# Joining neighbouring buffers: FFN weights in 2 MB blocks with 16 KB rows instead of 1 MB with 8 KB

## The chip, the cores and the metric

The kernel runs as one program on all 8 cores of a Trainium2 chip. Each core computes 64 of the 512 tokens in full; the cores exchange nothing, and each of them reads all weights from the chip's memory. The time is that of the slowest core, in microseconds on the device.

## What is computed

One layer over x (512 tokens, width 2048, all in float32), with 256 memory tokens:

```python
u = rms_norm(h, norm_mix);  p = u @ w_in
o_fox = forgetting_attention(...)          # 6 heads
o_gdn = gated_deltanet(...)                # 6 heads, chunks of 64 tokens
o_mem = memory_attention(...)              # 4 heads
h = h + concat(o_fox, o_gdn, o_mem) @ w_out        # 2048 x 2048
gate, up = split(rms_norm(h, norm_ffn) @ w_gate_up)  # 2048 x 11264
h = h + (silu(gate) * up) @ w_down                   # 5632 x 2048
```

## The kernel before

**Stages.** Weights are cut into units. 128 units of w_in and w_mem_kv (16 groups of 8) feed the heads; then come 32 units of w_out (512 KB each, 128 partitions of 4 KB), then 264 units of the FFN, in the order of `ffn_plan`: the 16 gate-and-up units of chunk 0, then for each of the 11 chunks of 512 hidden columns the 16 units of the next chunk and the 8 down units of this one. TensorE takes a unit in `mm_unit` (lines 632 to 638): it waits until the unit's block has landed, multiplies (line 637), and counts `unit_done` up.

**Blocks and places.** SyncE loads blocks. A block of the projection is one or two small units (512 KB, 4 KB rows). From w_out on a block is two units, 1 MB, a row of 8 KB on each of the 128 partitions: 16 blocks of w_out and 132 of the FFN, 148 in all. I count them as output block 0 to 147. They go to 22 places of 1 MB (`PLACES`, lines 161 to 164): 8 early ones (extra0, extra1, spare, own0, own1, ring1, own2, split2), 13 freed ones (big0 to big7 in the memory of the normed tokens, ring0, split0, split1, part0, part1), and one late one, part2. `place_of` (line 167) gives the first 21 output blocks the early and freed places in order, and then starts again at extra0, so that part2 comes for the first time as output block 42; from there every place comes again after 22 blocks. Output blocks 0 to 15 hold w_out; output block 20 is in part1 and output block 21 in extra0.

**Order of the loads.** All of them are issued by SyncE, in one queue, in the order of the blocks (`load`, lines 562 to 597; the loops at 603 to 608). The early ones are slipped in among the projection's blocks. `load` waits first until the place is free. For a place used before that is `unit_done` of the last unit in it (line 593). For a first use it is a condition of its own: the big places wait for units of the last projection group (line 574), and part2 waits for `gdn_mixed` to reach 3 (line 590), which is when VectorE has multiplied out the last of the three pairs of DeltaNet heads (line 1558), since the memory of part2 holds tiles of that computation. Whatever stands behind a waiting load in the queue waits with it.

**Around the change.** The last DeltaNet pair is a chain of small operations on TensorE, ScalarE and VectorE. Between its steps TensorE does the output projection, `out_unit` (line 939). Units 28 to 31 need the last pair, so they come after line 1558. Then h is normed, and the FFN begins. At the end SyncE stores the two halves of the output (line 614).

Of the kernel before, what the change touches and what calls it, by code (L numbers as in the profile page):

```python
# [28 lines left out]
P = 128  # L29
# [16 lines left out]
KD = D_MODEL // P  # L46
# [28 lines left out]
N_OWN = len(OWN_COLS)  # L75
# [9 lines left out]
SLOT = 1024  # L85
SCRATCH = 256
UPG = KD // 2
VPG = 2 * UPG
OUT_UNIT0 = N_GROUPS * UPG
# [17 lines left out]
N_CHUNKS = FF // 512  # L107
# [30 lines left out]
N_UNITS = FFN_UNIT0 + len(FFN)  # L138
# [13 lines left out]


BLOCKS = [[u] for u in range(N_OWN * UPG)]
BLOCKS += [[u, u + 1] for u in range(N_OWN * UPG, N_UNITS, 2)]
N_PROJ = sum(b[0] < OUT_UNIT0 for b in BLOCKS)

# [1 line left out]
EARLY_PLACES = ["extra0", "extra1", "spare", "own0", "own1", "ring1", "own2", "split2"]  # L161
FREED_PLACES = [*(f"big{i}" for i in range(RAW_BIG)), "ring0", "split0", "split1", "part0", "part1"]
LATE_PLACES = ["part2"]
PLACES = EARLY_PLACES + FREED_PLACES + LATE_PLACES


def place_of(i):

    first = len(EARLY_PLACES) + len(FREED_PLACES)
    return PLACES[i] if i < first else (EARLY_PLACES + FREED_PLACES + LATE_PLACES)[(i - first) % len(PLACES)]  # L170


PLACE = {}

N_WIDE = N_OWN * UPG
assert N_WIDE % RAW == 0 and N_PROJ % 2 == 0
_last = {"ring0": N_PROJ - 1, "ring1": N_WIDE - 1}
for _i in range(len(BLOCKS) - N_PROJ):
    _p = place_of(_i)
    PLACE[N_PROJ + _i] = _p, _last.get(_p, -1)  # L180
    _last[_p] = N_PROJ + _i
EARLY_AT = [40, 46, 52, 60, 68, 93, 97, 101]
assert len(EARLY_AT) == len(EARLY_PLACES)
BLOCK_OF = {u: i for i, b in enumerate(BLOCKS) for u in b}
# [52 lines left out]
def build(nc, x, mem, w_proj, w_out, w_gate_up, w_down, const, gate_mats, par, mask, keep, carry, gate_rows, out):  # L237
    ctx = ExitStack()
    with ctx:
        at = [1024 + SCRATCH]  # L240

        def place(name, cols, dt=F32, offset=None):

            if offset is None:
                offset = at[0]
                at[0] += -(-4 * cols // 32) * 32
            return nc.alloc_sbuf_tensor_at(name, [P, cols], dt, offset=offset)
# [5 lines left out]
        big_raw = place("big_raw", RAW_BIG * 2 * SLOT, F32, x_at)  # L253
        assert RAW_BIG * 2 * SLOT <= 2 * KD * SEQ
        w_raw = place("w_raw", RAW * SLOT)
        extra_raw = place("extra_raw", 2 * 2 * SLOT)
# [3 lines left out]
        split_raw = place("split_raw", 3 * 2 * SLOT, F32, split_at)  # L260
# [8 lines left out]
        out_raw = place("out_raw", 4 * SLOT, F32, m_at)  # L269
# [14 lines left out]
        res_t = place("tokens", TT * D_MODEL)  # L284
# [162 lines left out]
        places = {f"big{i}": two(big_raw, i // 2 + RAW_BIG // 2 * (i % 2)) for i in range(RAW_BIG)}  # L447
# [3 lines left out]
        for i in range(3):  # L451
            places |= {f"split{i}": two(split_raw, i), f"part{i}": two(res_t, i)}

        sems = {}

        def sem(name):
            if name not in sems:
                sems[name] = ctx.enter_context(nc.semaphore(name))
            return sems[name]

        raw_ready = [sem(f"raw_ready{i}") for i in range(RAW)]
        place_ready = {p: sem(f"{p}_ready") if p[:-1] != "ring" else raw_ready[2 * int(p[-1])] for p in PLACES}
        hi_done, lo_done, unit_done = sem("hi_done"), sem("lo_done"), sem("unit_done")

        def block_slot(b):

            if b < N_PROJ:
                ring = RAW if b < N_WIDE else 2
# [5 lines left out]
        def block_source(b):  # L474
            if b < N_PROJ:
                return w_proj[b]
            i = b - N_PROJ
            if i < KD:
                return w_out[i]
            what, c, k, *hf = FFN[BLOCKS[b][0] - FFN_UNIT0]  # L480
            return w_gate_up[c, k // 2] if what == "gu" else w_down[c, hf[0], k // 2]

        block_count = {}
        block_at = []
# [76 lines left out]
        def _(sp):  # L561
            def load(b):
# [31 lines left out]
                elif before >= 0:  # L594

                    sp.wait_ge(lo_done, BLOCKS[before][-1] + 1)
                sp.dma_start(dst, block_source(b)).then_inc(ready, 16)

            x_v = x.rearrange("(t p) c -> p t c", p=P)
# [1213 lines left out]
```

## Time and profile before

| | us |
|---|---|
| median of 3 runs | 951.19 (950.23 to 966.3) |
| the profiled execution | 943.61 |
| its span, slowest core | 941.8 |
| TensorE busy | 802.6 (85%) |
| DMA queue of SyncE | 216.55 MB, 69.6% of the 16 engines' span |

The span is the time from the first to the last instruction of the slowest core. The profile gives each engine's busy time, the granted clock of TensorE, and the busy share of the core's 16 DMA engines with what they moved. A load shows twice: when SyncE issued it, and how long after that it had landed.

### The profile page before, as it was taken

The page shows a single profiled execution, that of the slowest core. Times are in us where ns is not written, and L with a number is a line of the kernel's source. Part 1 is how long each engine was busy: PE and PEld are TensorE (multiplying, and loading weights), DVE is VectorE, ACT ScalarE, POOL GpSimd, SP SyncE. Part 2 cuts the span into 40 slices and gives each one's busy share as a digit, 9 for nine tenths or more (in the row PEclk, how much of TensorE's full clock was granted, in tenths as well). Part 3 has the DMA queues.
Part 4 walks back from the last instruction along what each step waited for, and adds up shares of the span by engine and source line. Part 5 has one row for each costly group of instructions (what it writes and reads, how often), then busy time and mean ns, then how long its engine had stood idle before and what let it go on. Part 6 is the DMA issues. An engine that isn't in the chain of part 4 may idle for free.

```text
span 941.8 us, 12034 instructions; the slowest of 8 cores (936.3 to 941.8 us)
## 1 busy us (share of the span) xinstructions
PE 802.6 (85%) x5044; PEld 508.9 (54%) x5044; DVE 324.8 (34%) x555; ACT 270.6 (29%) x459; POOL 57.0 (6%) x85
## 2 busy tenths in 40 slices
PE   2998899999999999999999888999676666666656
PEld 1778899888777888777776453333111111111111
DVE  3666866468454567353464512000000000000000
ACT  5754557455354355233333201100000000000000
POOL 0320000001110001110100200000000000000000
PEclk9997999999999999999999959999999999999999
DMA  9635578665434341323429999999999999999996
GB/s 285 211 114 146 171 225 258 198 199 174 136 97 139 117 143 46 113 55 114 140 76 307 346 344 325 330 343 349 339 334 345 342 339 340 342 346 333 344 343 228
DMA packets 40966, 223.11 MB, mean 237 GB/s; under 512 B 5467, under 2 KB 5723, under 8 KB 21201
## 3 DMA queue, kind: packets, MB, share of 16 engines
q1 hardware_dynamic: 37760, 216.55, 69.6%
q10 hardware_dynamic: 3153, 5.80, 2.0%
q8 instruction: 40, 0.66, 0.3%
q14 instruction: 13, 0.11, 0.0%
HBM read 221.77 MB, written 0.56 MB: 236 GB/s over the span
## 4 chain that ended last, share of the span: by engine, by line
PE 55%; DMA 34%; DVE 8%; ACT 2%; issue 1%; SPq 0%; ACTq 0%; DVEq 0%
PE psum L624 11%; DMA w_raw<-in_w_down 11%; PE psum L625 9%; PE psum L626 9%; PE psum L637 9%; DMA w_raw<-in_w_gate_up 7%; DMA out_raw<-in_w_gate_up 4%; DMA big_raw<-in_w_gate_up 3%; DMA split_raw<-in_w_gate_up 3%; DMA own_raw<-in_w_down 3%; PE psum L896 2%; DMA tokens<-in_x 2%; PE psum L880 1%; PE psum L643 1%; PE psum L642 1%
## 5 line engine op out<-in xcount | busy, mean ns | idle before, releaser
L624 PE MATMUL psum<-x_hi,w_hi 128*128 128x512 f32 x384 | 160.1, 417 | 0.6 <-ACT work L1092 0.6
L625 PE MATMUL psum<-x_lo,w_hi 128*128 128x512 f32 x384 | 151.0, 393 | 0.0
L1043 ACT ACTIVATE w_hi<-w_raw 128x1024 fp32r<-128x1024 f32 (+1 forms) x128 | 118.0, 923 | 101.2 <-PE psum L643 40.5
L1353 DVE TENSOR_TENSOR w_lo<-w_raw,w_hi 128x1024 fp32r<-128x1024 f32 x88 | 108.0, 1229 | 47.2 <-ACT w_hi L1043 47.1
L1655 DVE TENSOR_TENSOR act_prod<-psum,work 128x256 f32<-128x256 f32 x11 | 4.7, 425 | 321.7 <-ACT work L1333 321.7
L626 PE MATMUL psum<-x_hi,w_lo 128*128 128x512 f32 x224 | 88.4, 394 | 0.0
L1328 ACT ACTIVATE work<-psum,small 128x512 f32<-128x512 f32 x11 | 7.6, 688 | 269.2 <-PE psum L637 269.2
L624 PEld LDWEIGHTS psum<-x_hi,w_hi 128*128 128x128 f32 x384 | 72.7, 189 | 19.5 <-issue 5.2
L625 PEld LDWEIGHTS psum<-x_lo,w_hi 128*128 128x128 f32 x384 | 72.9, 190 | 11.2
L637 PE MATMUL psum<-big_raw,work 128*64 128x512 f32 x232 | 54.7, 601 | 23.2 <-DMA big_raw<-in_w_gate_up 23.2
L626 PE MATMUL psum<-x_hi,w_hi 128*128 128x512 f32 x160 | 62.6, 392 | 0.0
L637 PEld LDWEIGHTS psum<-big_raw,work 128*64 128x64 f32 x232 | 15.0, 136 | 62.3 <-DMA big_raw<-in_w_gate_up 36.9
L626 PEld LDWEIGHTS psum<-x_hi,w_lo 128*128 128x128 f32 x224 | 42.5, 190 | 9.7
L637 PE MATMUL psum<-big_raw,act_prod 128*64 128x512 f32 x152 | 36.5, 601 | 11.1 <-DMA big_raw<-in_w_down 11.1
L637 PE MATMUL psum<-tokens,work 128*64 128x512 f32 x136 | 33.3, 616 | 13.1 <-DMA tokens<-in_w_gate_up 13.1
L624 PE MATMUL psum<-um_hi,w_hi 128*128 128x256 f32 x128 | 39.4, 308 | 3.7 <-DVE w_lo L1353 2.7
L625 PE MATMUL psum<-um_lo,w_hi 128*128 128x256 f32 x128 | 37.2, 291 | 0.0
L626 PE MATMUL psum<-um_hi,w_lo 128*128 128x256 f32 x128 | 37.1, 290 | 0.0
L1353 DVE TENSOR_TENSOR w_hi<-w_raw,w_hi 128x512 fp32r<-128x512 f32 x40 | 28.3, 708 | 21.7 <-ACT w_hi L1043 21.7
L643 PE MATMUL psum<-w_lo,x_own 128*128 128x256 f32 x128 | 33.7, 285 | 0.0
L626 PEld LDWEIGHTS psum<-x_hi,w_hi 128*128 128x128 f32 x160 | 30.0, 188 | 6.7
L642 PE MATMUL psum<-w_hi,x_own 128*128 128x256 f32 x128 | 33.5, 283 | 0.0
(297 smaller groups left out, 1132.5 us busy)
## 6 DMA issues: line engine op xcount, KB each, us to landing
w_raw<-in_w_proj SPq DMA_DIRECT2D x108, 512.0 KB, 3.9
big_raw<-in_w_gate_up SPq DMA_DIRECT2D x29, 1024.0 KB, 32.9
big_raw<-in_w_down SPq DMA_DIRECT2D x19, 1024.0 KB, 33.4
tokens<-in_w_gate_up SPq DMA_DIRECT2D x17, 1024.0 KB, 33.4
split_raw<-in_w_gate_up SPq DMA_DIRECT2D x12, 1024.0 KB, 31.1
extra_raw<-in_w_gate_up SPq DMA_DIRECT2D x10, 1024.0 KB, 33.5
big_raw<-in_w_out SPq DMA_DIRECT2D x8, 1024.0 KB, 12.1
w_raw<-in_w_gate_up SPq DMA_DIRECT2D x8, 1024.0 KB, 32.1
```

Source lines behind the costliest of these rows:

```text
L624: mm(dst, ahi, bhi, start=first, stop=False)
L625: mm(dst, ahi, blo, start=False, stop=False)
L626: return mm(dst, alo, bhi, start=False, stop=last)
L637: ins = mm(acc[OWN * q:OWN * q + OWN, :], own, raw_unit(u)[:, 512 * q:512 * q + 512], start=first, stop=last)
L642: mm(dst, own, hi, start=first, stop=False)
L643: return mm(dst, own, lo, start=False, stop=last)
L880: last = mm(y_ps[s, 64 * c:64 * c + 64], coup[s, (l - 1) % 2, c], inv[s, 0, c], start=True, stop=True)
L896: last = mm(xy, yb[s, c], part(inv[s, 1, c], l, False), start=True, stop=True)
L1043: fn(split_slots(u)[0], raw_unit(u), ACT.Copy).then_inc(hi_done, 1)
L1328: fn(gu_tok, bank[c % 2], ACT.Copy, scale=r2).then_inc(sem("gu_copied"), 1)
L1353: tt(lo, raw_unit(u), hi.bitcast(F32), ALU.subtract).then_inc(lo_done, 1)
L1655: tt(act_prod[:, c % 2], turned[:, :, 1, :], silu_gate, ALU.mult).then_inc(sem("act_mult"), 1)
```

## The change

From the second use of a place on, two places that lie next to each other in memory are one place of 2 MB, and the block in it is four units with a row of 16 KB per partition. The two places of own2 and split2, which aren't neighbours, go on as single places, and so do the last two blocks. w_gate_up and w_down are laid out on the host in pieces of 2 MB with rows of 16 KB; a 1 MB block of the FFN reads half of each row. The first use of the places goes through all of `PLACES`, in their order. The 148 output blocks become 92: 22 single ones of the first use, then 56 of 2 MB and 14 single ones. A joined load waits for the later of the last uses of its two places. The waits inside `load` are as they were.

```diff
-def place_of(i):
-    first = len(EARLY_PLACES) + len(FREED_PLACES)
-    return PLACES[i] if i < first else (EARLY_PLACES + FREED_PLACES + LATE_PLACES)[(i - first) % len(PLACES)]
+JOINED_PLACES = {"extra": ("extra0", "extra1"), "own": ("own0", "own1"), "lone": ("own2", "split2"),
+                 "big_a": ("big0", "big2"), "big_b": ("big1", "big3"), "big_c": ("big4", "big6"), "big_d": ("big5", "big7"),
+                 "ring": ("ring0", "ring1"), "split": ("split0", "split1"), "part": ("part0", "part1"),
+                 "rest": ("part2", "spare")}
...
+def _put(units, place, members):
+    PLACE[len(BLOCKS)] = place, max(_last.get(p, -1) for p in members)
+    for p in members:
+        _last[p] = len(BLOCKS)
+    BLOCKS.append(list(units))
+
+
+for _i, _p in enumerate(PLACES):
+    _put(range(OUT_UNIT0 + 2 * _i, OUT_UNIT0 + 2 * _i + 2), _p, [_p])
+for _i, _u in enumerate(range(OUT_UNIT0 + 2 * len(PLACES), N_UNITS, 4)):
+    _p = list(JOINED_PLACES)[_i % len(JOINED_PLACES)]
+    if _p == "lone" or _u + 4 == N_UNITS:
+        for _j, _m in enumerate(JOINED_PLACES[_p]):
+            _put(range(_u + 2 * _j, _u + 2 * _j + 2), _m, [_m])
+    else:
+        _put(range(_u, _u + 4), _p, JOINED_PLACES[_p])
...
-            return w_gate_up[c, k // 2] if what == "gu" else w_down[c, hf[0], k // 2]
+            cols = slice(SLOT * (k % 4), SLOT * (k % 4 + len(BLOCKS[b])))
+            return w_gate_up[c, k // 4][:, cols] if what == "gu" else w_down[c, hf[0]][:, cols]
```

## Rows read from the trace of the kernel before

**Rows 1.** Span and granted clock of two of the eight cores.

```profile
core 3: 941.8 us, clock 0.979
core 5: 936.3 us, clock 0.990
```

**Rows 2.** The page: DMA share in tenths and GB/s, 40 slices of 23.5 us.

```profile
DMA  9635578665434341323429999999999999999996
GB/s 285 211 114 146 171 225 258 198 199 174 136 97 139 117 143 46 113 55 114 140 76 307 346 344 325 330 343 349 339 334 345 342 339 340 342 346 333 344 343 228
```

**Rows 3.** Chain that ended last, late pieces: start, us, what.

```profile
633.35 32.64 DMA split_raw<-in_w_gate_up
...
904.37 31.04 DMA w_raw<-in_w_down
935.55 1.95 PE psum L637 x8
```

**Rows 4.** Stretches of core 3: us, busy us by engine, PEclk, DMA share, GB/s.

```profile
core 3: us, PE busy (x) PEld busy (x) DVE busy (x) ACT busy (x) POOL busy (x), PEclk, DMA share, GB/s
150.00:160.00 10.00, 9.48 (x74) 8.55 (x72) 7.00 (x12) 5.44 (x9) 0.00 (x0) 1.00 1.00 306
495.00:505.00 10.00, 10.00 (x45) 8.28 (x45) 3.71 (x6) 3.81 (x5) 1.67 (x2) 1.00 0.97 296
536.00:578.00 42.00, 34.71 (x336) 20.03 (x332) 7.68 (x24) 4.86 (x16) 0.85 (x1) 0.76 1.00 346
545.00:555.00 10.00, 9.27 (x88) 5.71 (x89) 1.53 (x5) 0.82 (x2) 0.00 (x0) 0.50 0.99 340
578.00:595.00 17.00, 16.64 (x72) 5.91 (x74) 3.36 (x9) 1.91 (x6) 0.41 (x2) 0.90 0.94 306
645.00:925.00 280.00, 186.90 (x784) 51.63 (x780) 3.40 (x8) 8.57 (x16) 0.00 (x0) 0.99 1.00 341
925.00:935.00 10.00, 7.70 (x32) 2.29 (x32) 0.69 (x1) 0.00 (x0) 0.00 (x0) 1.00 0.73 261
```

**Rows 5.** DMA of 600 to 930 us in 40 slices of 8.25 us.

```profile
DMA  9999999999999999999999999999999999999999
GB/s 323 350 333 356 350 339 351 339 343 332 324 336 346 355 331 345 346 337 354 337 340 319 352 344 335 347 343 351 346 344 342 337 328 342 346 339 336 349 351 341
```

**Rows 6.** SyncE's queue in time: start us, us, its loads.

```profile
495.01 15.93 SPq L597 DMA_DIRECT2D big_raw<-in_w_out  x8
...
516.85 1.08 SPq L597 DMA_DIRECT2D tokens<-in_w_gate_up  x2
517.99 1.20 SPq L597 DMA_DIRECT2D extra_raw<-in_w_gate_up  x2
...
536.73 0.33 SPq L597 DMA_DIRECT2D split_raw<-in_w_gate_up  x1
```

**Rows 7.** Part0 and part1's loads, issued 516.85 to 517.9: time to landing.

```profile
DMA to landing us min/median/max: 22.4/23.6/24.8
```

**Rows 8.** Extra0's load, issued at 517.99: time to landing.

```profile
DMA to landing us min/median/max: 27.2/27.2/27.2
```

**Rows 9.** Big0's load, issued at 495.01 into an idle queue: time to landing.

```profile
DMA to landing us min/median/max: 7.0/7.0/7.0
```

**Rows 10.** VectorE in time, end of the last DeltaNet pair.

```profile
577.81 0.35 DVE L1558 TENSOR_TENSOR mix<-psum,tokens 128x64 f32<-128x64 f32 x2
```

**Rows 11.** TensorE in time: last out units, then the first FFN units.

```profile
578.22 5.19 PE L637 MATMUL psum<-big_raw,mix 128*64 128x512 f32 x16 [1.52 <-DVE mix L1558]
584.85 1.94 PE L637 MATMUL psum<-w_raw,work 128*64 128x512 f32 x8
```

**Rows 12.** Line 1558 on cores 5 and 7: ns, first and last start.

```profile
L1558 DVE TENSOR_TENSOR mix<-psum,tokens x6: 214/220/227, 307.5 to 568.9; 128x64 f32<-128x64 f32 x6
L1558 DVE TENSOR_TENSOR mix<-psum,tokens x6: 214/220/227, 310.4 to 578.7; 128x64 f32<-128x64 f32 x6
```

**Rows 13.** Matmuls from big_raw in the output projection, ns min/median/max.

```profile
L637 PE MATMUL psum<-big_raw,mix x64: 592/643/1113, 540.2 to 582.8; 128*64 128x512 f32 x64
```

More of the change, by code:

```diff
@@ L154 @@
 BLOCKS = [[u] for u in range(N_OWN * UPG)]
-BLOCKS += [[u, u + 1] for u in range(N_OWN * UPG, N_UNITS, 2)]
-N_PROJ = sum(b[0] < OUT_UNIT0 for b in BLOCKS)
+BLOCKS += [[u, u + 1] for u in range(N_OWN * UPG, OUT_UNIT0, 2)]
+N_PROJ = len(BLOCKS)
 EARLY_PLACES = ["extra0", "extra1", "spare", "own0", "own1", "ring1", "own2", "split2"]
@@ L177 @@
 _last = {"ring0": N_PROJ - 1, "ring1": N_WIDE - 1}
[L178 to L181, printed above, removed]
+def _put(units, place, members):
[12 more added lines that the diff above has]
+        _put(range(_u, _u + 4), _p, JOINED_PLACES[_p])
+assert BLOCKS[-1][-1] == N_UNITS - 1
 EARLY_AT = [40, 46, 52, 60, 68, 93, 97, 101]
@@ L452, in build @@
             places |= {f"split{i}": two(split_raw, i), f"part{i}": two(res_t, i)}
+        for p, (first, second) in JOINED_PLACES.items():
+            if p != "lone":
+                names = {"extra": extra_raw, "own": out_raw, "ring": w_raw, "split": split_raw[:, 0:4 * SLOT],
+                         "part": res_t[:, 0:4 * SLOT], "rest": res_t[:, 4 * SLOT:8 * SLOT]}
+                if p[:3] == "big":
+                    at_ = 4 * SLOT * (int(first[-1]) // 4 + 2 * (int(first[-1]) % 2))
+                    names[p] = big_raw[:, at_:at_ + 4 * SLOT]
+                places[p] = names[p][:, :]
         sems = {}
@@ L462, in build @@
         place_ready = {p: sem(f"{p}_ready") if p[:-1] != "ring" else raw_ready[2 * int(p[-1])] for p in PLACES}
+        place_ready |= {p: place_ready[first] for p, (first, _) in JOINED_PLACES.items()}
         hi_done, lo_done, unit_done = sem("hi_done"), sem("lo_done"), sem("unit_done")
@@ L1787 @@
         .reshape(KD, 2, P, SLOT).transpose(0, 2, 1, 3).reshape(KD, P, 2 * SLOT)
-    a["w_gate_up"] = a["w_gate_up"].reshape(KD // 2, 2, P, 2, N_CHUNKS, 512).transpose(4, 0, 2, 1, 3, 5) \
-        .reshape(N_CHUNKS, KD // 2, P, 2 * SLOT)
-    a["w_down"] = a["w_down"].reshape(N_CHUNKS, 2, 2, P, 2, SLOT).transpose(0, 4, 1, 3, 2, 5) \
-        .reshape(N_CHUNKS, 2, 2, P, 2 * SLOT)
+    a["w_gate_up"] = a["w_gate_up"].reshape(KD // 4, 4, P, 2, N_CHUNKS, 512).transpose(4, 0, 2, 1, 3, 5) \
+        .reshape(N_CHUNKS, KD // 4, P, 4 * SLOT)
+    a["w_down"] = a["w_down"].reshape(N_CHUNKS, 4, P, 2, SLOT).transpose(0, 3, 2, 1, 4) \
+        .reshape(N_CHUNKS, 2, P, 4 * SLOT)
     for n in ("w_out", "w_gate_up", "w_down"):
```

## The prediction, made before the changed kernel had run

> **What bounds the kernel now.** I read the spans first: the cores lie within 5.5 us, and the granted clock is 0.979 and more [rows 1], so no core stands out. Then the page's slices. The reader is to see a border in the DMA lines: up to slice 20 the engines are partly idle, and from the slice that begins at 494 us they are at 9 tenths to the end, near 340 GB/s [rows 2]. The chain of waits says the same from the other end: from 633 us on it is nearly all loads, each step some 30 us from issue to landing, and only the last matmuls follow the last load [rows 3]. The stretches put numbers to it. From 645 to 925 us the DMA share is 1.00 at 341 GB/s, while TensorE is busy for 186.9 of 280 us [rows 4]. So from 495 us to the end the time is the time of the stream: bytes over rate, plus whatever the stream stands still.
>
> SyncE's queue tells how that stream starts. The first big place is loaded at 495.01; by 518 the queue has given out the other big places, ring0, the split places, part0 and part1, and then, in the same breath, extra0 (518.0) and the following ones [rows 6]. Part1 is output block 20. Its load lands 24.8 us after it was issued, near 517.4: 542.2 [rows 7]. Output block 21, extra0, lands at 518.0 + 27.2 = 545.2 [rows 8]. The last block is issued at 904.37 and takes 31.04, so it lands at 935.4 [rows 3]. Hence 126 blocks in 935.4 - 545.2 = 390.2 us, 3.10 us for 1.05 MB. At 341 GB/s a block takes 3.075 us.
>
> **The change, part by part.**
>
> *Output block 21 moves from extra0 to part2.* The description speaks of second uses, but the first round now takes all 22 places, part2 too. Its load waits for `gdn_mixed` to be 3. VectorE ends that multiplication at 577.81 + 0.35 = 578.2 [rows 10]. In the kernel before, this wait stood at output block 42, more than 20 loads further on, and the queue had enough to do ahead of it. Now it stands at 518 us, with the whole rest of the weights behind it, 127 of 148 blocks. What has been issued by then is 13 blocks (8 big, ring0, two split, two part); they have landed by 542.2. From there until 578.2 nothing of SyncE is under way, in a stretch in which the stream before moved 346 GB/s at a share of 1.00 [rows 4]. Nothing behind the wait is wanted by TensorE at once; what is lost is stream time, and the stream sets the end.
>
> The sum, for core 3. Block 21 is issued at 578.2 into an idle queue. Big0 was such a load: 7.0 us to landing [rows 9]. So block 21 lands at 585.2. The other 126 follow at the saturated rate, 126 x 3.075 = 387.5, which gives 972.7; over the measured 390.2 it is 975.4. The difference of the two is the spread among the 16 engines at the end (the last 10 us of the stream run at a share of 0.73 [rows 4]) and a dip of the stream before at 578 to 595 us (306 GB/s [rows 4]: 17 x (1 - 306/341) = 1.7 us), which the filled places now take away. I take back the dip and keep the spread: 973.7 to 975.4, say 975.0. That is 39.6 us later than 935.4. What follows the last landing (last matmuls, addition, store: 941.8 - 935.4 = 6.4 us) stays.
>
> *Does the stream stand still again after 578?* Extra, own and lone need output blocks up to 7, big_a and big_b blocks 10 and 11; all of these are done by 578.2, as only units 28 to 31 (blocks 14, 15) are left for after line 1558 [rows 11]. Part2, extra, own, two lone, big_a and big_b are 11 blocks, 34 us of stream. Big_c and big_d need blocks 14 and 15, which end at 583.4; ring needs block 16, begun at 584.85 and ended 1.94 us later [rows 11]. No stop. TensorE finds blocks 16 to 20 loaded, spends 9 us on them, and waits for landings from about 595 on (before: from 633). That idle time costs nothing by itself.
>
> *Joining.* A joined place is free when the second half is used up, and its block can be used when all four units are there. Before, a load landed some 31 us after issue, ten blocks deep in the queue [rows 3], with 22 places for them. Now nine or ten joined places can be in the queue while TensorE uses one: the queue stays full. TensorE needs 1.94 us for two units [rows 11], so about 3.7 us for four, and a joined block comes every 6.15 us. At the end the last two blocks are single ones. I put the joining of places at 0. Were the cover gone, it would be 3.7 us once, at the end.
>
> *Rows of 16 KB.* 56 blocks of 2.097 MB, 117.4 MB, 344 us at 341 GB/s, get half as many rows. The trace before has no row of 16 KB. Bound below: between 4 KB rows (306 GB/s at share 1.00, 150 to 160 us) and 8 KB rows (341 GB/s) [rows 4] a row costs 16 x 4096/306e3 = 0.214 us and 16 x 8192/341e3 = 0.384 us on its engine, so 0.044 us beside its bytes. Half of that saved is 0.022 of 0.384, 5.7%: 361 GB/s, and 344 - 325 = 19 us less. Bound above: wider rows might fall worse on the memory. The lowest of 40 saturated slices with 8 KB rows is 319 GB/s [rows 5]: 117.4/0.319 - 344 = 24 us more. The same slices reach from 319 to 356 with equal rows and equal share [rows 5], so what a row takes is mostly set by something that the engines share, not by its own fixed part. I take a tenth of the lower bound: -2 us.
>
> The page "HBM Reference" of the Trainium skill ("Specifications (TRN2)") states that two cores of a memory domain get about 358 GB/s each when both stream. By it the gain of wider rows ends at 358: 344.3 - 327.9 = 16 us, and the sum would be 39.6 - 16 = +23 us in place of +37.6; the trace's 341 lies under that share and does not contradict it. The page "DMA: Bandwidth & Descriptors" ("Rules for kernel authors") asks for 1 MiB and more in a transfer, and its table has more GB/s for still larger ones; this case's share of 1.00 with 1 MB transfers in a queue ten deep shows no pause between transfers that a larger one could fill.
>
> **Sum.** +39.6 - 2 = +37.6 us. The profiled execution took 943.61, so its counterpart takes 981. The median of the runs shown is 951.19, 7.6 us longer; I add the difference to it: 988.8, about 989 us, +4.0%.
>
> **Rivals.**
> 1. *Wider rows pay in full.* For it: the 4 KB and 8 KB rows above. Against: the swing at equal rows. The stall stays; 39.6 - 19 = +20.6: 972 us. Chance 0.10.
> 2. *Wider rows cost.* Lock-stepped 16 KB rows at 319 GB/s: 39.6 + 24 = +64: 1015 us. Nothing in the trace shows it but that such slices exist. Chance 0.09.
> 3. *TensorE's clock.* From 595 on TensorE works 3.7 us and then waits about 2.5 us, where before it had 1.94 and 1.15. Between 545 and 555 us it was granted 0.50 of full speed (1.2 of 2.4 GHz), after a stretch with small matmuls and waits, and matmuls took up to 1113 instead of 592 ns [rows 4, 13]. At that level a joined block takes about 7.4 us, more than its 6.15, and TensorE would set the pace: 60 blocks x 1.2 us = up to +72 us on top; a slow TensorE, however, has no more gaps, which speaks for a return. In the FFN before, the clock stood at 0.99 with a third of the time idle [rows 4]. If half the blocks were hit: 37.6 + 36: 1025 us. Chance 0.04.
> 4. *The other side: not slower at all.* The stall is covered if the 56 joined blocks stream in 344 - 39.6 = 304.7 us, which is 385 GB/s; within 2% (970 us) it takes 344 - 20.6 = 324, 363 GB/s. The best single slice with 8 KB rows is 356 [rows 5]. Chance 0.02 for under 951, 0.05 for 951 to 970.
> 5. *The wait ends earlier.* Line 1558 ends between 569 and 579 us on the cores [rows 12]. The slowest core counts, and each that is early only shortens its own stall: on core 5 it is 9 us less, and its time would be about 980. The time is not the one of that core. That the moved wait binds at all needs only the order of the queue and the 36 us between 542.2 and 578.2; I see no way round it, and it is in every case above.
>
> **How the numbers follow.** The forecast has 0.70, rivals 1 to 4 have 0.10, 0.09, 0.04 and 0.07. Its own range is 980 to 996 (rate gain 0 to 9 us, the run's own 7.6 us either way halved). The range for 8 in 10 cuts off the 385 GB/s case and the worst of rivals 2 and 3: 972 to 1006. Two per cent, 19 us, is about what a measurement of this kernel can tell from no change: slower 0.93, the forecast and rivals 1 to 3; within 0.06 and faster 0.01, out of the 0.07 of rival 4, since faster by 2% takes 117.4/(344 - 58.6), 411 GB/s.
>
> **What would show it.** Right: the DMA share falls to 0 to 0.1 between about 542 and 578 us; SyncE's longest wait is at the load of line 597 behind VectorE's line 1558, near 60 us; TensorE waits for landings from about 595 us on; from 600 us the share is 1.00 at 341 to 346 GB/s; the last landing to the end is 6 to 7 us. A rate of 358 to 361 would make rival 1 right, one under 335 rival 2, a granted clock under 0.95 in the FFN rival 3. Wrong altogether: no hole in the DMA line before 578.

## The result, and the profile after

| | before | changed |
|---|---|---|
| median, us | 951.19 of 3 runs, 958.75 with a fourth | 988.71 of 4 runs (983.46 to 1002.88) |
| ratio of the times | | 1.0381, 95% interval 1.0293 to 1.047 |
| profiled execution, span of the slowest core | 941.8 | 988.7 |
| spans of the cores | 936.3 to 941.8 | 974.1 to 988.7 |

The forecast was 989.0 us, 4.0% more than 951.19. The profiled spans differ by 46.9 us, where the forecast had 37.6 (on the time of the profiled execution: 981 forecast, 990.5 measured).

In some runs of every kernel, the one before included, a pair of cores ends 15 us or more behind the others at a lower clock, a delay that the traced ones have already near 325 us, long before the stage that the change touches; the runs without it I call undisturbed, and the ratios go by them where there are any.

In the page of the changed kernel the granted clock, the DMA share and the rate over 40 slices (24.7 us each) stand against [rows 2]:

```profile
PEclk9997999999999999999999599877878777777778
DMA  9645578564433432233289039999999999999996
GB/s 273 200 110 160 182 216 256 187 186 141 152 107 112 134 93 89 67 113 128 74 251 341 35 103 323 339 342 340 343 337 342 331 343 341 341 342 340 330 349 231
```

The border at 494 us is there, then come two slices (543 to 593 us) at a share of 0 and 3 tenths, 35 and 103 GB/s, where before the stream went on at 325 to 344. And there is something that was not there before: from slice 25 on (0 is the first) the clock stands at 7 and 8 tenths.

SyncE's queue, what it waited for in total, how often, and the longest; and the same queue in time, against [rows 6]. The changed lines have moved: line 597 is now 621, 637 is 661, 1558 is 1582.

```profile
SPq L621 <- PE psum L661: 290.6, 66, 15.2
...
SPq L621 <- DVE mix L1582: 60.6, 1, 60.6
```

```profile
499.87 16.00 SPq L621 DMA_DIRECT2D big_raw<-in_w_out  x8
...
521.71 61.85 SPq L621 DMA_DIRECT2D tokens<-in_w_gate_up  x3
583.62 0.42 SPq L621 DMA_DIRECT2D extra_raw<-in_w_gate_up  x1
```

One wait of 60.6 us for VectorE's last DeltaNet multiplication, and behind it, at 583.62, the first joined load. The row at 521.71 holds three loads into `tokens`: part0, part1 and, as the third, part2, which waited.

Stretches of the slowest core, core 4, against [rows 4]; the columns are the same:

```profile
core 4: us, PE busy (x) PEld busy (x) DVE busy (x) ACT busy (x) POOL busy (x), PEclk, DMA share, GB/s
545.00:578.00 33.00, 28.81 (x242) 15.89 (x239) 6.06 (x19) 3.45 (x11) 0.00 (x0) 0.69 0.03 11
578.00:595.00 17.00, 14.90 (x89) 6.44 (x87) 3.37 (x7) 2.54 (x9) 0.41 (x2) 0.90 0.57 179
645.00:925.00 280.00, 217.96 (x752) 63.84 (x749) 2.97 (x7) 8.18 (x15) 0.00 (x0) 0.77 1.00 340
965.00:975.00 10.00, 6.14 (x30) 2.13 (x28) 0.42 (x1) 0.38 (x1) 0.00 (x0) 0.97 0.97 335
975.00:989.00 14.00, 9.66 (x32) 3.05 (x28) 1.38 (x2) 0.00 (x0) 0.00 (x0) 0.74 0.40 140
```

In the hole 11 GB/s. From 645 to 925 us a share of 1.00 and 340 GB/s, with rows of 16 KB, as good as the 341 with rows of 8 KB. TensorE is busy for 218 us in place of 187, at a mean clock of 0.77. The mean has two parts: most of the time the clock stands at 0.81 here, between its two levels of 0.50 (1.2 GHz) and 1.00 (2.4 GHz), with short falls to 0.50. On core 6, in the same run, it stands at 1.00 between such falls. One stretch, on core 4 and on core 6:

```profile
720.00:730.00 10.00, 7.99 (x32) 2.24 (x30) 0.00 (x0) 0.00 (x0) 0.00 (x0) 0.81 0.99 334
```

```profile
720.00:730.00 10.00, 6.16 (x28) 1.97 (x30) 0.00 (x0) 0.00 (x0) 0.00 (x0) 1.00 0.99 336
```

The end of core 4, in order of time, with one of its stretches:

```profile
968.98 3.65 PE L661 MATMUL psum<-big_raw,act_prod 128*64 128x512 f32 x16 [1.78 <-DMA big_raw<-in_w_down]
...
974.72 5.74 PE L661 MATMUL psum<-big_raw,act_prod 128*64 128x512 f32 x16 [2.08 <-DMA big_raw<-in_w_down]
...
980.26 4.41 PE L661 MATMUL psum<-w_raw,act_prod 128*64 128x512 f32 x16
...
984.70 0.69 DVE L1682 TENSOR_TENSOR nc_row<-psum,nc_row 128x512 f32<-128x512 f32 x1 [3.51 <-PE psum L661]
```

```profile
974.00:979.00 5.00, 4.28 (x12) 1.58 (x14) 0.00 (x0) 0.00 (x0) 0.00 (x0) 0.60 0.88 374
```

At 974.72 a joined block has landed, and TensorE takes 5.74 us for its four units, at a mean clock of 0.60, where it took 3.65 us at 968.98. The two single blocks from `w_raw` follow without a wait. The later of them was issued at 931.8 and took 47.7 us, so the last landing is at 979.5, and 9.2 us follow it, where the kernel before had 6.4. So TensorE, no longer the load, is last.

### The profile page after: what moved, and what is told of

It is laid out like the page before. It is cut to its first block, busy times and chain, and to the rows that moved or that the text cites. A ratio compares the mean times of both kernels' runs of the same rounds, so it can differ in the third digit from the quotient of the medians.

```text
span 988.7 us, 11978 instructions; the slowest of 8 cores (974.1 to 988.7 us)
## 1 busy us (share of the span) xinstructions
PE 857.0 (87%) x5044; PEld 528.2 (53%) x5044; DVE 325.2 (33%) x555; ACT 270.4 (27%) x459; POOL 57.3 (6%) x85
## 4 chain that ended last, share of the span: by engine, by line
PE 74%; DMA 8%; DVE 7%; another core or an unknown queue 7%; ACT 2%; issue 2%; SPq 0%; ACTq 0%; DVEq 0%
PE psum L661 30%; PE psum L648 10%; PE psum L649 9%; PE psum L650 9%; DMA w_raw<-in_w_gate_up 5%; PE psum L920 2%; DMA tokens<-in_x 2%; PE psum L904 1%; PE psum L667 1%; PE psum L666 1%; DVE w_lo L1377 1%; DMA w_raw<-in_w_proj 1%; DVE work L1501 1%; PE psum L942 1%
## 5 line engine op out<-in xcount | busy, mean ns | idle before, releaser
L661 PE MATMUL psum<-big_raw,work 128*64 128x512 f32 x240 | 71.5, 753 | 29.9 <-DMA big_raw<-in_w_gate_up 29.9
L648 PEld LDWEIGHTS psum<-x_hi,w_hi 128*128 128x128 f32 x384 | 73.0, 190 | 21.6 <-issue 7.2
L661 PEld LDWEIGHTS psum<-big_raw,work 128*64 128x64 f32 x240 | 20.1, 167 | 81.6 <-issue 44.0
L661 PE MATMUL psum<-big_raw,act_prod 128*64 128x512 f32 x144 | 42.9, 741 | 16.4 <-DMA big_raw<-in_w_down 16.4
L661 PE MATMUL psum<-tokens,work 128*64 128x512 f32 x136 | 35.3, 665 | 8.2 <-DMA tokens<-in_w_gate_up 8.2
L661 PEld LDWEIGHTS psum<-big_raw,act_prod 128*64 128x64 f32 x144 | 12.5, 162 | 42.3 <-issue 42.3
L661 PE MATMUL psum<-extra_raw,work 128*64 128x512 f32 x80 | 25.7, 801 | 10.9 <-DMA extra_raw<-in_w_gate_up 10.9
```

What stands on the lines that cost most here:

```text
L648: mm(dst, ahi, bhi, start=first, stop=False)
L661: ins = mm(acc[OWN * q:OWN * q + OWN, :], own, raw_unit(u)[:, 512 * q:512 * q + 512], start=first, stop=last)
```

## The experiments

Two theories stood at the start. **The stall**: output block 21 waits in part2 for the last DeltaNet pair, and the stream, which sets the end, stands still for 36 us. **The joining**: blocks of 2 MB, rows of 16 KB, or what they do to TensorE, cost the time.

Beside the ratios I use the median over the 8 cores of a run, and of these the median over the undisturbed runs (called core median; over all runs where I say so). Kernels that were measured together ran on one chip and are compared with the same runs of the kernel before. In the diffs "..." marks what is left out.

### The stall alone, and half of it

```diff
# stall_alone
-    return PLACES[i] if i < first else (EARLY_PLACES + FREED_PLACES + LATE_PLACES)[(i - first) % len(PLACES)]
+    return PLACES[i % len(PLACES)]
# stall_half: part2 four loads later
+    return PLACES[i] if i < first else (EARLY_PLACES[:4] + LATE_PLACES + EARLY_PLACES[4:] + FREED_PLACES)[(i - first) % len(PLACES)]
```

> Blocks of 1 MB with 8 KB rows as before; only output block 21 goes to part2 instead of extra0, so the first round takes all 22 places. If the wait of part2 on the last DeltaNet pair is what costs: DMA share near 0 between 542 and 578 us, and 36 to 41 us more than the kernel before, about 990 us, with the granted clock of the FFN at 0.97 and more as before. If the joined blocks or the 16 KB rows cost: no more than 5 us over the kernel before.

> As the run with the stall alone, but part2 comes as output block 25, after four more loads. If stream time is what is lost, each load ahead of the wait covers its 3.1 us: 12.4 us less stall, about 27 us over the kernel before, 978 us. If the wait cost something of its own, whatever stood before it, the time would be that of the stall alone, 990 us; if it cost nothing, 951 us.

Measured for the stall alone: 983.51 us, ratio 1.0385 (1.0342 to 1.0429), the same as that of the whole change. Core median 974.5 against 941.4, +33.1. Its slowest core, core 1, in stretches, in VectorE's time, the landing of the load into part2, and TensorE's last matmuls:

```profile
core 1: us, PE busy (x) PEld busy (x) DVE busy (x) ACT busy (x) POOL busy (x), PEclk, DMA share, GB/s
545.00:570.00 25.00, 22.33 (x174) 12.38 (x176) 4.33 (x16) 2.49 (x8) 0.00 (x0) 0.69 0.00 1
645.00:925.00 280.00, 182.31 (x760) 49.80 (x758) 3.39 (x8) 8.57 (x16) 0.00 (x0) 0.99 1.00 341
```

```profile
577.68 0.35 DVE L1558 TENSOR_TENSOR mix<-psum,tokens 128x64 f32<-128x64 f32 x2
```

```profile
DMA to landing us min/median/max: 6.6/6.6/6.6
```

```profile
972.36 1.94 PE L637 MATMUL psum<-big_raw,act_prod 128*64 128x512 f32 x8 [0.50 <-DMA big_raw<-in_w_down]
```

The hole moves 1 GB/s; afterwards 341 GB/s at a clock of 0.99. The sum can be followed here without the joining: 577.68 + 0.35 = 578.0, +6.6 is 584.6, and 126 blocks later, at 972.36, the last one is taken: 3.077 us a block, which is 341 GB/s to the end.

Part2 four loads later: 976.61 us, ratio 1.024 (1.0209 to 1.0271). The core median is 963.4, 11.1 us less than with the whole stall, and the time of the undisturbed runs 13.6 us less (968.6 against 982.2): within 1.3 us the 12.4 us of four loads. In the queue of core 4, its slowest:

```profile
523.49 0.90 SPq L597 DMA_DIRECT2D out_raw<-in_w_gate_up  x1
580.75 0.33 SPq L597 DMA_DIRECT2D tokens<-in_w_gate_up  x1
```

The fourth extra load goes out at 523.49, the next at 580.75, after the same wait. A wait costs what the queue ahead of it doesn't cover. The rival that joining costs the time is out as the main cause.

The spans of the single cores tell the same. In the run of the stall alone, cores 1 and 6: their span, then for core 1 and after it for core 6 the last start (second of the two times) of line 1558, and a stretch ahead of it:

```profile
core 1: 978.3 us, clock 0.982
...
core 6: 969.8 us, clock 0.991
```

```profile
L1558 DVE TENSOR_TENSOR mix<-psum,tokens x6: 214/220/225, 309.5 to 577.8; 128x64 f32<-128x64 f32 x6
```

```profile
545.00:565.00 20.00, 17.98 (x144) 10.26 (x144) 3.06 (x10) 2.04 (x6) 0.00 (x0) 0.61 0.01 1
```

```profile
L1558 DVE TENSOR_TENSOR mix<-psum,tokens x6: 214/220/224, 310.3 to 571.7; 128x64 f32<-128x64 f32 x6
```

```profile
545.00:565.00 20.00, 16.25 (x182) 8.84 (x182) 5.20 (x17) 2.70 (x9) 0.00 (x0) 1.00 0.00 1
```

6.1 us later there, after a clock of 0.61 against 1.00; 8.5 us later at the end. Before, line 1558 on core 5 began 9.8 us ahead of core 7 [rows 12], and the spans lay within 5.5 us [rows 1], since the stream didn't ask for it. The move has put a small chain that depends on the clock into the chain of the end.

How much a wait costs also depends on the neighbour. Cores 0 and 1 in the same run, 575 to 580 us, when core 1 still waits and core 0 no longer does:

```profile
575.00:580.00 5.00, 4.86 (x20) 1.62 (x16) 1.97 (x3) 1.27 (x4) 0.41 (x2) 0.79 0.94 393
```

```profile
575.00:580.00 5.00, 3.04 (x18) 1.48 (x18) 0.65 (x3) 1.02 (x4) 0.00 (x0) 0.77 0.00 0
```

Core 0 moves 393 GB/s while its neighbour moves nothing, where each has 341 to 342 when both stream. It is the same in the three other pairs (428, 369 and 424 GB/s beside 157, 100 and 0). So the 341 GB/s is not what the engines of one core can move, but what each of two cores gets when both stream; the DMA share is near 1.00 in either case and doesn't tell them apart. The core that is released first gets some of its lost time back. That this makes the 8.5 us out of the 6.1 was not tried by itself.

### Lumps alone

```diff
                 pe.wait_ge(block_slot(b)[1], block_at[b])
+                if u >= OUT_UNIT0 + 44 and (u - OUT_UNIT0) % 4 == 0 and u + 4 < N_UNITS:
+                    pe.wait_ge(block_slot(b + 1)[1], block_at[b + 1])
```

> Loads as in the kernel before (1 MB, 8 KB rows, no stall). Only TensorE differs: before the first unit of each four it waits for both 1 MB blocks, so it gets work in the lumps of the joined blocks. If the lumps lower TensorE's clock: 0.77 to 0.93 granted from 645 to 925 us against 0.99 before, with the stream at 341 GB/s all the same and 0 to 4 us on the time, all at the end. If the clock fell for another reason (rows, fuller queue, the stall): 0.97 and more here.

Measured: 946.4 us, ratio 0.9982 (0.9938 to 1.0027), core median 941.7 against 941.4. Core 2, 645 to 925 us:

```profile
645.00:925.00 280.00, 189.38 (x760) 64.03 (x756) 3.39 (x8) 8.56 (x16) 0.00 (x0) 0.93 1.00 341
```

One of the falls on this core, TensorE in time and the stretch:

```profile
717.16 5.35 PE L639 MATMUL psum<-big_raw,work 128*64 128x512 f32 x16 [2.50 <-DMA big_raw<-in_w_gate_up]
```

```profile
718.00:721.00 3.00, 3.00 (x10) 1.08 (x8) 0.00 (x0) 0.00 (x0) 0.00 (x0) 0.53 1.08 360
```

TensorE had waited for 2.50 us, and its next four units took 5.35 us at 0.53. The clock is 0.93 (0.90 to 0.93 over the cores) where the kernel before had 0.99. So work in lumps of four units is enough to bring the clock down some of the way, and at this depth it costs nothing that can be measured. With joined blocks it is lower on most cores, 0.77 to 0.93 in the changed kernel; the lowest means are those of cores whose clock stands at 0.81 for long. In the changed kernel it does so in 27 to 50 of the 70 stretches of 4 us on six cores, here in 7 at most; why is open.

### Joined without the stall

```diff
-for _i, _p in enumerate(PLACES):
+for _i, _p in enumerate(EARLY_PLACES + FREED_PLACES + ["extra0"]):
...
+JOINED_ORDER = list(JOINED_PLACES)[1:] + ["extra"]
...
-    _p = list(JOINED_PLACES)[_i % len(JOINED_PLACES)]
+    _p = JOINED_ORDER[_i % len(JOINED_PLACES)]
```

> The joined 2 MB blocks with 16 KB rows, but output block 21 goes to extra0 as in the kernel before, the joined places then follow from own on, with extra last, and part2's wait on the last DeltaNet pair stands ahead of the first load into the joined place rest. If the stall is what costs: no hole in the DMA line, 341 GB/s from 600 us on, and within 5 us of the kernel before, 951 to 956 us, the few us being TensorE's backlog after the last landing. If joining or the rows cost: 980 us and more. If the rows of 16 KB paid: 361 GB/s and under 940 us.

Measured: 970.84 us in the median of four runs; the one undisturbed run had 957.0, and its core median is 948.6 against 941.4 (952.6 against 941.6 over all runs). So 7 to 11 us were still lost: neither theory had said so. SyncE's queue and the stretches of core 6:

```profile
537.45 0.33 SPq L623 DMA_DIRECT2D split_raw<-in_w_gate_up  x1
559.68 18.52 SPq L623 DMA_DIRECT2D big_raw<-in_w_gate_up  x3
579.89 0.33 SPq L623 DMA_DIRECT2D big_raw<-in_w_down  x1
```

```profile
555.00:560.00 5.00, 4.33 (x36) 1.81 (x34) 1.10 (x3) 0.99 (x3) 0.00 (x0) 1.00 0.38 129
560.00:570.00 10.00, 8.37 (x66) 3.89 (x64) 2.36 (x10) 1.12 (x5) 0.00 (x0) 1.00 0.97 365
570.00:575.00 5.00, 3.04 (x38) 2.41 (x40) 0.65 (x3) 1.02 (x4) 0.00 (x0) 0.99 0.33 111
575.00:585.00 10.00, 9.86 (x42) 3.45 (x40) 2.73 (x4) 1.45 (x4) 0.41 (x2) 0.84 0.62 229
```

A joined place is free when the later of its two is, and here that makes two holes. The first: big_a waits for output block 10, where the kernel before asked only for block 8 at that point (its load went out at 549.12). From 537.45 to 559.68 nothing is issued, the queue runs empty, and at 555 to 560 us the share is 0.38. The second: the three joined loads that start at 559.68 take until 578.2, since big_c waits for output block 14, which itself needs the last DeltaNet pair. At 570 to 575 us the share is 0.33, at 575 to 585 it is 0.62. In the kernel before, that wait came five blocks later, at output block 35 instead of 30. In the changed kernel both waits fall into the stall: on core 4 the share is 0.98 and more from 585 us on.

### Joined from the third use on, its rows, its end

```diff
# joined_late: as above, and the second round stays single
+SINGLES = EARLY_PLACES + FREED_PLACES + PLACES + ["extra0"]
+for _i, _p in enumerate(SINGLES):
# joined_late_8k: a 2 MB block read as two pieces with 8 KB rows, in one transfer
+                two_ = w_gate_up[c, k // 2:k // 2 + 2] if what == "gu" else w_down[c, hf[0], 0:2]
+                return two_.rearrange("a p c -> p a c")
# joined_late_tail: the last 32 units single
-    if _p == "lone" or _u + 4 == N_UNITS:
+    if _p == "lone" or _u + 32 >= N_UNITS:
```

> Places join only from their third use on: the first two rounds and one more block are single 1 MB blocks in the order of the kernel before, with part2 last in the second round; after that 2 MB blocks with 16 KB rows. The kernel joined without the stall had a smaller hole, from about 571 to 578 us, where a joined big place waited for output block 14. If that hole is what it lost: no hole here, 341 GB/s throughout, a granted clock of 0.77 to 0.93 in the FFN all the same, and 0 to 5 us over the kernel before. If the joined places or the rows cost in the steady stream: 10 us or more over it.

> As the kernel that joins from the third use on, but a 2 MB block is read as two pieces with 8 KB rows, in one transfer. If the row length has no part in it: the same rate, within 2 GB/s, the same clock, the same time within 3 us. If 16 KB rows give or cost something: a rate that differs by more than 1%, 3 us and more.

> As the kernel that joins from the third use on, but the last eight groups of four units are single 1 MB blocks. If the joined blocks cost only by the backlog that TensorE has at the last landing, at a lower clock: the clock is back at 1.00 in the last 50 us and the time is that of the kernel before within 2 us. If the clock has no part in the end: no difference from the kernel that joins from the third use on.

| core median, all runs, us | this | before | |
|---|---|---|---|
| joined from the third use | 938.3 | 940.0 | -1.7 |
| the same with 8 KB rows | 941.8 | 940.0 | +1.8 |
| the same as the first, single at the end | 937.9 | 940.0 | -2.1 |

(Over the undisturbed runs alone the first two are -1.2 and +1.7.) The holes are gone: in the first of the three, 575 to 595 us runs at 297 GB/s and more on all cores. The stream from 645 to 925 us on core 0, first with 16 KB rows, then with 8 KB rows in the same 2 MB transfers:

```profile
645.00:925.00 280.00, 213.54 (x772) 64.44 (x770) 3.40 (x8) 8.57 (x16) 0.00 (x0) 0.82 1.00 344
```

```profile
645.00:925.00 280.00, 217.84 (x764) 64.63 (x761) 3.40 (x8) 8.58 (x16) 0.00 (x0) 0.78 1.00 341
```

344 against 341 GB/s, on every core of the two runs the same way (344 to 345 against 340 to 342). The expectation that row length has no part was wrong: 1%, some 3 us. With 8 KB rows the kernel is measurably slower than before, 1.0034 (1.0015 to 1.0053). The kernel that is single at the end did not get its clock back (core 0, 900 to 938 us):

```profile
900.00:938.00 38.00, 28.68 (x100) 7.52 (x100) 1.81 (x3) 1.07 (x2) 0.00 (x0) 0.81 0.85 291
```

and differs from the first by 0.4 us, less than I can tell. Its runs were 955.93 to 957.78 us, none of them undisturbed.

### The changed kernel again, and with 8 KB rows

> The changed kernel once more, on the chip of the next two. Its stream ran at 341 GB/s, while the kernel that joins from the third use on ran at 344 to 345 with the same rows. If that difference lay in the chip: 344 to 345 here, and 35 us over the kernel before in the median of the cores. If it lies in the order of the loads: 341 again and 38 us.

```diff
# changed_8k_rows: the changed kernel with the edit of joined_late_8k
```

> The changed kernel, stall and joined places and all, but each 2 MB block is read as two pieces with 8 KB rows in one transfer. If the row length gives 1% of the rate wherever it is used: 341 GB/s beside 344 to 345 of the changed kernel on this chip, and some 3 to 4 us more. If the rate of the changed kernel is 341 for its own reason: no difference between the two.

> The kernel that joins from the third use on, once more and with more rounds. 344 to 345 GB/s, median of the cores 1 to 3 us under the kernel before, slowest core within 2 us of it. If the earlier gain was chance: the same span as the kernel before or more.

The changed kernel: ratio 1.0403 (1.0378 to 1.0428), core median 972.5 against 939.8, +32.7. With 8 KB rows: 1.0407 (1.0387 to 1.0428), 975.8, +36.0. Core 0 of both, 645 to 925 us:

```profile
645.00:925.00 280.00, 197.87 (x772) 62.08 (x770) 3.40 (x8) 8.56 (x16) 0.00 (x0) 0.90 1.00 345
```

```profile
645.00:925.00 280.00, 214.65 (x754) 63.59 (x756) 3.40 (x8) 8.56 (x16) 0.00 (x0) 0.79 0.99 340
```

345 against 340 GB/s on this core, some 1% over all cores (343 to 345 against 340 to 342). So here the wide rows do give 1%, in the changed kernel too, and 3.3 us of the core median; the slowest core, by which the time goes, differs by less than 1 us. In the first run of the changed kernel they had given nothing (340 to 342 on all cores). The same program in another run: the rate of the wide rows isn't the same everywhere, and what decides it is open.

Joined from the third use on, again: 957.25 us in the median, core median over all runs 939.4 against 940.2; its undisturbed run 942.97, where those of the kernel before had 942.94 to 944.92. The gain of joining without any hole is 1 to 2 us, within what these runs can tell. It is the sum of two parts: with 8 KB rows the joined kernel is 1.7 to 1.8 us slower than before, and the wide rows give some 3.5 us back.

## Why the prediction was right, and where it was off

**The number.** The mechanism was right, but that the median agrees with the forecast to less than 1 us is luck. The stall was put 2.7 us too large, and the 2 us that wide rows were to give weren't there in that run; against these stand the spread of the cores and the end, which the sum left out. The profiled execution took some 9 us more than the 981 forecast.

**What bounds the kernel.** Right: a stall of the stream came out at the end almost us for us, in two sizes (33.1 and 22.0 us of core median, for 36 and 24 us of hole by the rows of core 3, whose last pair ends late). What the prediction did not see is that a core gets more than 341 GB/s while its neighbour stands still, 393 and 424 in the run of the stall alone.

**Output block 21 moves to part2.** Right, and it is the whole of the result: the stall alone has the ratio of the whole change. The hole, the 60 us of SyncE's wait and its releaser are as foretold. One term of the sum was too large. To the 972.7 us of 126 blocks at 341 GB/s I had added the spread of the engines and a slow start, out of the stream before, and took 975.0 for the last landing. The stall alone on core 1 had line 1558 end at the same 578.0 and took its last block at 972.36. Without that addition the stall is 36.9 us, not 39.6.

**Core 3 stands for all.** This was missing from the sum. I had core 3's 578.2 and said of the other cores only that an early one is early. In the profiled run of the changed kernel core 4 ended the pair at 582.86 + 0.35 = 583.2, and became the slowest. It was late before it came to anything that the change touches: its first big load goes out at 499.87, that of core 3 before at 495.01. Its 46.9 us come apart so: 36.9; 5.0 for 583.2 against 578.2; 133.2 MB at 340 and not 341 GB/s, 1.1; 2.8 for the longer end; 1.1 are left over.

**Does the stream stand still again after 578?** Right for the changed kernel. But the check was made only for a queue that had already waited for 578; without the stall the joined places make two holes of their own, 7 to 11 us, which the working didn't see because they lay inside the larger one.

**Joining at 0.** Off. With the cover of the stream it cost nothing in the middle, as said. At the end it cost: the last joined block was worked off at a mean clock of 0.60 and the two single ones after it, and the 6.4 us that I let stay after the last landing became 9.2 on core 4. The price I had named for it, 3.7 us, was near the 2.8 in size; I had taken it as covered. In the kernel without a hole, joining with the old rows cost 1.7 to 1.8 us of core median.

**Rows of 16 KB, -2 us.** 0 in the first run of the changed kernel, -3.3 of core median in the later one. Neither 5.7% (rival 1) nor a loss (rival 2). The reason that I gave, that what a row takes is mostly set by something that the engines share, fits: half as many rows gave some 1%, where the two-point sum from 4 KB and 8 KB rows had 5.7%, and the rates of cores 0 and 1 above show a limit that is shared. The page "HBM Reference" of the Trainium skill ("Specifications (TRN2)") has about 358 GB/s for each of two cores that stream at once; the traces agree, with less: 341 to 342 for each core before, and no stretch of 280 us here came above 346, so the 16 us of the sum by that page were not there to be had. The advice of the Trainium skill, "DMA: Bandwidth & Descriptors" ("Rules for kernel authors"), for transfers of 1 MiB and more is met before and after; 2 MB with the old rows ran at the old 340 to 342.

**TensorE's clock (rival 3).** Half right, and underrated at 0.04: the clock did fall, to means of 0.77 to 0.93 between 645 and 925 us. But the rival had half the blocks at the half level, 7.4 us each, and TensorE as the pace. On core 4 most of the time passed at 0.81, where four units take 4.43 us, and falls to 0.50 were short: TensorE was busy for 218 of 280 us, the stream stayed at a share of 1.00, and what it cost lay in the last 10 us. By my bound of 0.95 the rival would be right by the clock, and it is wrong by the time.

**The other side (rival 4)** needed 385 GB/s, or 363 for 2%, over the whole stream; the most over 280 us was 346.

## What to carry to other kernels

When buffers are put in a new order, list for each first use what it waits for, and read it in the order of the queue that issues it: one buffer that is freed late holds up every load behind it, and where the stream of weights sets the end, the hole costs what the loads ahead don't cover (four loads more ahead, 11 to 14 us less). Joining two buffers moves each wait to the later of the two; check it with the queue as it would run without the other changes. Larger rows brought some 1% of the rate, larger blocks nothing, to a stream that was already at a DMA share of 1.00.

## What the runs showed that I had not expected

TensorE's granted clock fell from 0.99 to 0.90 to 0.93 by nothing but waiting for two 1 MB blocks in place of one, with the same work and the same rate of loads; with joined blocks it went down to 0.77, where it stood at 0.81 for most of the time.

A core whose neighbour stood still moved 393 and 424 GB/s over 5 us, with the same rows and blocks that gave 341 to 342 when both streamed.

Wide rows gave 343 to 345 against 340 to 342 GB/s in two kernels beside their twins with 8 KB rows, each pair on its own chip, and 340 to 342 in another run of one of them.

How many bytes SyncE's queue holds is not constant. A 2 MB load of 16 KB rows in the changed kernel, and one of 8 KB rows, from issue to landing (KB each, median us):

```profile
big_raw<-in_w_gate_up SPq DMA_DIRECT2D x10, 2048.0 KB, 56.9
```

```profile
big_raw<-in_w_gate_up SPq DMA_DIRECT2D x6, 2048.0 KB, 40.4
```

At about 6.1 us for each 2 MB these are some 9 and 6.6 transfers deep, 8 and 16 rows per engine in each; the 1 MB loads before were 10 deep with 8 rows [rows 3]. That is 18, 13 and 10 MB, and 74, 106 and 80 rows per engine. Neither is constant, the rows less far from it; what bounds the queue was not tried by itself, and with 22 MB of places the first may be bounded by these.
